# Conv branch interleaved with the latent-attention projection loop, conv taps on GpSimd

## The diff under test

The conv branch leaves its place behind attention. Its chunks are emitted inside the tile loop, two per tile: matmuls (`conv_pe`), a copy of the three products out of PSUM on VectorE (`conv_evac`), and the taps as separate multiplies and adds on GpSimd (`conv_pool`). Both chunks of a tile do their taps on GpSimd at the end of the loop body. The tap buffers `cxs` and `czb` are single. The piece for `lat` and the joined piece `uqkv` stay in their slots through the loop. The tile loop rotates over all 8 PSUM banks.

```diff
             pl.append(("lat", 8 * 672))
-            pl.append(("uq", 3 * 768))
-            pl.append(("ukv", 2 * 1024))
+            pl.append(("uqkv", 3 * 768 + 2 * 1024))
...
+    pieces["uqkv"] = np.concatenate([pieces["uq"], pieces["ukv"]], axis=1)
...
-    xcs = [units[0][0], units[1][0]]
-    d_xcs = [units[0][1], units[1][1]]
+    cxs, d_cxs = act_view(16, 2, F32, 512)
+    cgb, d_cgb = act_view(18, 2, F32, 512)
+    czb, d_czb = act_view(20, 2, F32, 512)
...
+    rot = {"i": 0, "n": 6}
...
+    def psum(hold=False):
+        i = rot["i"] % rot["n"]
         rot["i"] += 1
...
     npieces = len(plan) * ng
-    wstate = {"next_issue": 0, "next_use": 0}
-
-    def w_issue():
-        i = wstate["next_issue"]
-        if i >= npieces:
-            return
-        wstate["next_issue"] += 1
-        n, F = plan[i % len(plan)]
-        off = offs[i % len(plan)]
-        s = i % NSLOT
-        fw.dma("pool", s_w[s],
-               [lambda e, s=s, off=off, F=F: e.dma_start(out=wslot[s][:, 0:F], in_=ws_d[:, off:off + F])],
-               writes=[d_w[s]])
-
-    def w_get(name, hold=0):
+    wstate = {"next_issue": 0, "next_use": 0, "free": list(range(NSLOT)), "slot_of": {}, "held": {}}
+
+    def w_fill():
+        while wstate["free"] and wstate["next_issue"] < npieces:
+            i = wstate["next_issue"]
+            wstate["next_issue"] += 1
+            n, F = plan[i % len(plan)]
+            off = offs[i % len(plan)]
+            s_ = wstate["free"].pop(0)
+            wstate["slot_of"][i] = s_
+            fw.dma("pool", s_w[s_],
+                   [lambda e, s_=s_, off=off, F=F: e.dma_start(out=wslot[s_][:, 0:F], in_=ws_d[:, off:off + F])],
+                   writes=[d_w[s_]])
+
+    def w_get(name, keep=()):
         i = wstate["next_use"]
         wstate["next_use"] += 1
         n, F = plan[i % len(plan)]
         assert n == name, (n, name)
-        released = i - hold
-        while wstate["next_issue"] < min(npieces, released + NSLOT):
-            w_issue()
-        assert wstate["next_issue"] > i
-        s = i % NSLOT
-        return wslot[s], d_w[s], F
+        for hn in list(wstate["held"].keys()):
+            if hn not in keep:
+                hi = wstate["held"].pop(hn)
+                wstate["free"].append(wstate["slot_of"].pop(hi))
+        w_fill()
+        assert i in wstate["slot_of"], ("weight piece not issued (no free slot)", name)
+        wstate["held"][name] = i
+        s_ = wstate["slot_of"][i]
+        return wslot[s_], d_w[s_], F
...
-        wq, dwq, F = w_get("uq", hold=1)
-        wqv = wq[:, 0:F].rearrange("p (k n) -> p k n", k=3)
-        wk, dwk, F = w_get("ukv", hold=2)
-        wkv = wk[:, 0:F].rearrange("p (k n) -> p k n", k=2)
+        wqk, dwq, F = w_get("uqkv", keep=("lat",))
+        dwk = dwq
+        wqv = wqk[:, 0:2304].rearrange("p (k n) -> p k n", k=3)
+        wkv = wqk[:, 2304:4352].rearrange("p (k n) -> p k n", k=2)
...
-            tb_, d_tb = banks[6], d_bank[6]
+            tb_, d_tb = psum()
             tv = bview(tb_)
             for j in range(3):
                 op("pe", lambda e, j=j: e.transpose(out=tv[:, j, :], in_=qlb[:, j * 128:(j + 1) * 128], identity=identb[:]),
@@ -687,10 +696,10 @@
             op("dve", lambda e: e.tensor_tensor(out=lt5[:], in0=tv[:, 0:5, :],
                                                  in1=par[:, P_GQ:P_GQ + 5, None].broadcast_to([128, 5, 128]), op=ALU.mult),
                reads=[d_tb, d_par], writes=[d_lt5])
-            pq0, dpq0 = psum()
-            pq1, dpq1 = psum()
-            pk, dpk = psum()
-            pv, dpv = psum()
+            pq0, dpq0 = psum(hold=True)
+            pq1, dpq1 = psum(hold=True)
+            pk, dpk = psum(hold=True)
+            pv, dpv = psum(hold=True)
             for j in range(3):
                 op("pe", lambda e, j=j: e.matmul(pq0[:, 0:384], lhsT=lt5[:, j, :], rhs=wqv[:, j, 0:384],
                                                  start=(j == 0), stop=(j == 2)),
@@ -713,6 +722,8 @@
             b = tt % 2
             st = gi * TPG + tt
             pq0, dpq0, pq1, dpq1, pk, dpk, pv, dpv = T_.pop(tt)
+            for d_ in (dpq0, dpq1, dpk, dpv):
+                prelease(d_)
             rl_, d_rl_ = rl2[b], d_rl2[b]
             op("act", lambda e: e.activation(out=SQ[:, 0:4, :], in_=pq0[:, 0:384].rearrange("p (h d) -> p h d", h=4),
                                               func=AF.Square, scale=rl_[:, 0:1]),
@@ -770,8 +781,8 @@
         def late10(tt):
             st = gi * TPG + tt
             tsl = slice(tt * 128, (tt + 1) * 128)
-            tq, d_tq = banks[6], d_bank[6]
-            tk, d_tk = banks[7], d_bank[7]
+            tq, d_tq = psum()
+            tk, d_tk = psum()
             tqv, tkv = bview(tq), bview(tk)
             for h in range(NH):
                 op("pe", lambda e, h=h: e.transpose(out=tqv[0:96, h, :], in_=qf[:, h, :], identity=identb[:]),
@@ -786,51 +797,71 @@
                                                  scalar1=par[0:96, P_GKC:P_GKC + 1], scalar2=None, op0=ALU.mult),
                reads=[d_tk, d_par], writes=[d_KT[st]])
 
+
+        CV = {}
+
+        def conv_pe(c, keep):
+            wt, dw, F = w_get(f"conv{c}", keep=keep)
+            wv = wt[:, 0:F].rearrange("p (k i m) -> p k i m", k=8, i=3)
+            bks = [psum(hold=True), psum(hold=True), psum(hold=True)]
+            for i_, (pb_, dpb_) in enumerate(bks):
+                for k in range(8):
+                    op("pe", lambda e, k=k, i_=i_, pb_=pb_, wv=wv: e.matmul(pb_[:], lhsT=wv[:, k, i_, :], rhs=hT[:, k, :],
+                                                                           start=(k == 0), stop=(k == 7)),
+                       reads=[dw] + d_hT, writes=[dpb_], signal=(k == 7))
+            CV[c] = bks
+
+        def conv_evac(c):
+            (pxc, dpxc), (pgb, dpgb), (pgc, dpgc) = CV.pop(c)
+            for d_ in (dpxc, dpgb, dpgc):
+                prelease(d_)
+            b = c % 2
+            op("dve", lambda e: e.tensor_copy(out=cxs[:], in_=pxc[:]), reads=[dpxc], writes=[d_cxs])
+            if gi == 0:
+                op("dve", lambda e: e.memset(ub[b][:, 0:2], 0.0), writes=[d_ub[b]])
+            else:
+                op("dve", lambda e: e.tensor_copy(out=ub[b][:, 0:2], in_=carry[:, c, :]), reads=[d_carry[c]], writes=[d_ub[b]])
+            op("dve", lambda e: e.tensor_tensor(out=ub[b][:, 2:514], in0=pgc[:], in1=cxs[:], op=ALU.mult),
+               reads=[dpgc, d_cxs], writes=[d_ub[b]])
+            op("dve", lambda e: e.tensor_copy(out=sg[b][:], in_=pgb[:]), reads=[dpgb], writes=[d_sg[b]])
+
+        def conv_pool(c):
+            b = c % 2
+            cw0 = P_CW + c * 3
+            op("pool", lambda e: e.tensor_copy(out=carry[:, c, :], in_=ub[b][:, 512:514]), reads=[d_ub[b]], writes=[d_carry[c]])
+            op("pool", lambda e: e.tensor_tensor(out=czb[:], in0=ub[b][:, 0:512], in1=par[:, cw0:cw0 + 1].broadcast_to([128, 512]),
+                                                  op=ALU.mult), reads=[d_ub[b], d_par], writes=[d_czb])
+            for k_ in (1, 2):
+                op("pool", lambda e, k_=k_: e.tensor_tensor(out=cxs[:], in0=ub[b][:, k_:k_ + 512],
+                                                            in1=par[:, cw0 + k_:cw0 + k_ + 1].broadcast_to([128, 512]), op=ALU.mult),
+                   reads=[d_ub[b], d_par], writes=[d_cxs])
+                op("pool", lambda e: e.tensor_tensor(out=czb[:], in0=czb[:], in1=cxs[:], op=ALU.add),
+                   reads=[d_czb, d_cxs], writes=[d_czb])
+            op("pool", lambda e: e.tensor_tensor(out=convT[:, c, :], in0=sg[b][:], in1=czb[:], op=ALU.mult),
+               reads=[d_sg[b], d_czb], writes=[d_conv[c]])
+
+        CV_KEEP = ("lat", "uqkv")
+        rot["n"] = 8
+        rot["i"] = 0
         early1(0)
         early2(0)
         for tt in range(TPG):
             late6(tt)
+            conv_pe(2 * tt, CV_KEEP)
             if tt + 1 < TPG:
                 early1(tt + 1)
             late78(tt)
+            conv_evac(2 * tt)
+            conv_pe(2 * tt + 1, CV_KEEP)
             if tt + 1 < TPG:
                 early2(tt + 1)
             late9(tt)
+            conv_evac(2 * tt + 1)
             late10(tt)
+            conv_pool(2 * tt)
+            conv_pool(2 * tt + 1)
+        rot["n"] = 6
         checkpoint("m1")
-
-        def conv_chunk(c):
...
-            op("act", lambda e, b=b, pxc=pxc: e.activation(out=xcs[b][:], in_=pxc[:], func=AF.Copy), reads=[dpxc], writes=[d_xcs[b]])
...
-                op("dve", lambda e, b=b, c=c: e.tensor_copy(out=ub[b][:, 0:2], in_=carry[:, c, :]), reads=[d_carry[c]], writes=[d_ub[b]])
-            op("dve", lambda e, b=b, pgc=pgc: e.tensor_tensor(out=ub[b][:, 2:514], in0=pgc[:], in1=xcs[b][:], op=ALU.mult),
-               reads=[dpgc, d_xcs[b]], writes=[d_ub[b]])
-            op("dve", lambda e, b=b, c=c: e.tensor_copy(out=carry[:, c, :], in_=ub[b][:, 512:514]), reads=[d_ub[b]], writes=[d_carry[c]])
```

(59 more changed lines are left out.)

## What the kernel has to compute

```python
x = x + 0.5 * swiglu(rmsnorm(x, ffn1_norm), ffn1_w_gate, ffn1_w_up, ffn1_w_down)
h = rmsnorm(x, mix_norm)
proj = h @ w_in     # q_lat 384 | kv_lat 256 | k_rope 32 | xc 1024 | gB 1024 | gC 1024 | gate_logits 2048
...
q = (rmsnorm(q_lat, q_a_norm) @ w_uq).reshape(b, s, 8, 96)
c_kv = rmsnorm(kv_lat, kv_a_norm)
k_nope = (c_kv @ w_uk).reshape(b, s, 8, 64); v = (c_kv @ w_uv).reshape(b, s, 8, 64)
...                 # k = [k_nope, k_rope], rmsnorm per head, rope on the last 32 dims of q and k
y_a = causal_block_attention(q, k, v) @ w_proj_attn
u = gC * xc
up = jnp.pad(u, ((0, 0), (2, 0), (0, 0)))
z = conv_w[0] * up[:, :s] + conv_w[1] * up[:, 1:s + 1] + conv_w[2] * up[:, 2:s + 2]
y_b = (gB * z) @ w_proj_conv
gates = jax.nn.sigmoid(gate_logits + gate_bias)
x = x + (gates[..., :1024] * y_a + gates[..., 1024:] * y_b) @ w_out
x = x + 0.5 * swiglu(rmsnorm(x, ffn2_norm), ffn2_w_gate, ffn2_w_up, ffn2_w_down)
```

## Baseline

| | |
|---|---|
| time, median of 2 runs | 4120.36 us (4115.32 to 4125.41) |
| the profiled execution's own time | 4114.62 us |
| span of its slowest core | 4113.0 us |
| busy: PE, DVE, ACT, POOL | 3460.4, 1186.7, 1256.3, 418.7 us |
| chain that ended last | PE 68%, ACT 9%, DMA 8%, DVE 7%, issue 5%, POOL 2% |
| first group: first latent matmul (L660) starts | 170.06 us |
| first group: first attention matmul (L847) starts | 236.2 us |
| granted clock, 180 to 200, 200 to 220, 220 to 240 us | 0.83, 0.74, 0.57 |

### One profiled run, no edit

One profiled execution on the slowest core, in us unless ns is written; L12 is line 12 of the kernel. 1 busy time (PEld: TensorE's weight loads), 2 busy tenths in 40 slices (PEclk: granted clock), 3 DMA queues, 4 the chain that ended last, 5 costly groups with the idle time before them and its releaser, 6 DMA issues.

```text
span 4113.0 us, 50864 instructions; the slowest of 8 cores (4077.9 to 4113.0 us)
## 1 busy us (share of the span) xinstructions
PE 3460.4 (84%) x17504; PEld 1606.1 (39%) x17504; DVE 1186.7 (29%) x2282; ACT 1256.3 (31%) x2291; POOL 418.7 (10%) x813
## 2 busy tenths in 40 slices
PE   6778986889968898688997789969899588996889
PEld 3333433434333343343443334434344343443434
DVE  2252213432133211324122522134221342213321
ACT  2232213422145221372212322144221542215520
POOL 1110111001110011100110101110011100111000
PEclk9979997799979999789998799978999799997999
DMA  8556992568924689227895468925689146991367
GB/s 151 94 78 107 146 177 50 90 104 146 182 46 73 106 144 176 51 39 123 140 168 89 87 102 143 190 50 89 111 155 182 31 78 111 159 160 32 61 105 147
DMA packets 93082, 459.71 MB, mean 112 GB/s; under 512 B 9760, under 2 KB 9760, under 8 KB 81568
## 3 DMA queue, kind: packets, MB, share of 16 engines
q0 software_dynamic: 84096, 422.61, 62.1%
q1 hardware_dynamic: 8736, 33.85, 2.5%
HBM read 862.22 MB, written 16.78 MB: 214 GB/s over the span
## 4 chain that ended last, share of the span: by engine, by line
PE 68%; ACT 9%; DMA 8%; DVE 7%; issue 5%; POOL 2%; DVEq 0%; ACTq 0%; POOLq 0%; SPq 0%
PE bank L613 15%; PE bank L576 12%; PE bank L580 12%; PE bank L810 8%; DMA wslot<-ws 8%; PE bank L948 3%; PE bank L915 3%; PE bank L919 3%; ACT actT L851 3%; PE bank L870 2%; PE bank L907 2%; PE bank L847 2%; PE bank L911 2%; ACT junk L538 1%; ACT xn L548 1%
## 5 line engine op out<-in xcount | busy, mean ns | idle before, releaser
L576 PE MATMUL bank<-hT,wslot 128*128 128x512 bf16 x2816 | 679.7, 385 | 63.1 <-DMA wslot<-ws 36.8
L613 PE MATMUL bank<-wslot,actT 128*128 128x512 bf16 x2816 | 647.7, 393 | 51.9 <-DMA wslot<-ws 48.0
L580 PE MATMUL bank<-hT,wslot 128*128 128x512 bf16 x2816 | 665.4, 379 | 0.0
L508 POOL DMA_DIRECT2D wslot<-ws x584 | 309.0, 529 | 3205.9 <-PE bank L580 1160.0
L586 DVE TENSOR_TENSOR actT<-sg,bank 128x512 bf16<-128x512 f32 x352 | 242.2, 688 | 1048.2 <-PE bank L580 966.4
L584 ACT ACTIVATE sg<-bank 128x512 f32<-128x512 f32 x352 | 210.2, 597 | 983.7 <-PE bank L576 983.5
L613 PEld LDWEIGHTS bank<-wslot,actT 128*128 128x128 bf16 x2816 | 281.7, 101 | 405.4 <-issue 102.6
L576 PEld LDWEIGHTS bank<-hT,wslot 128*128 128x128 bf16 x2816 | 274.8, 99 | 411.3 <-issue 98.1
L580 PEld LDWEIGHTS bank<-hT,wslot 128*128 128x128 bf16 x2816 | 276.1, 98 | 334.9 <-issue 4.7
L851 ACT ACTIVATE actT<-bank,negM 128x512 bf16<-128x512 f32 (+3 forms) x640 | 349.0, 635 | 41.7 <-PE bank L847 17.5
L810 PE MATMUL bank<-hT,wslot 128*128 128x512 bf16 x1536 | 342.6, 387 | 0.0
(11 more groups left out here) (119 smaller groups left out, 2663.4 us busy)
## 6 DMA issues: line engine op xcount, KB each, us to landing
wslot<-ws POOLq DMA_DIRECT2D x360, 512.0 KB, 6.9
wslot<-ws POOLq DMA_DIRECT2D x64, 1408.0 KB, 19.6
wslot<-ws POOLq DMA_DIRECT2D x64, 896.0 KB, 9.3
wslot<-ws POOLq DMA_DIRECT2D x64, 768.0 KB, 8.9
xres<-x SPq DMA_DIRECT2D x8, 2048.0 KB, 24.2
wslot<-ws POOLq DMA_DIRECT2D x16, 1024.0 KB, 9.8
out<-xres SPq DMA_DIRECT2D x8, 2048.0 KB, 17.7
wslot<-ws POOLq DMA_DIRECT2D x8, 1344.0 KB, 20.5
```

Of the source, the lines that this page charges most:

```text
L508: [lambda e, s=s, off=off, F=F: e.dma_start(out=wslot[s][:, 0:F], in_=ws_d[:, off:off + F])],
L576: op("pe", lambda e, k=k, wv=wv, bg=bg: e.matmul(bg[:], lhsT=wv[:, 0, k, :], rhs=hT[:, k, :], start=(k == 0), stop=(k == 7)), reads=[dw] + ...
L580: op("pe", lambda e, k=k, wv=wv, bu=bu: e.matmul(bu[:], lhsT=wv[:, 1, k, :], rhs=hT[:, k, :], start=(k == 0), stop=(k == 7)), reads=[dw] + ...
L613: op("pe", lambda e, kk=kk, kc=kc, tt=tt, wv=wv, ab=ab: e.matmul(ab[:], lhsT=actT[:, kc, tt * 128:(tt + 1) * 128], rhs=wv[:, kk, :], start ...
```

## On the chip

Run time went up by 7.5%.

The changed kernel takes 7.5% longer: the ratio of the times is 1.0748, 95% interval 1.0729 to 1.0766, which on 4115 us is about 308 us. The profiled execution took 4431.28 us, with a span of 4429.7 us on its slowest core, against 4114.62 and 4113.0 us.

The account below looks back on a forecast made before the run. It took the tile loop as latency-bound, conv as TensorE-bound, and GpSimd's queue as closing a ring: 160 us a group instead of 111. Eight times 49 is 390 us, less up to 22, giving 4480 us, range 4330 to 4640.

Parts of the forecast that it names:

- A turn is about 38 us: GpSimd's queue in the tile loop: rotary, evacuation, taps, weight DMA and matmuls in a row, about 38 us against TensorE's 16.
- I estimate 1.0 us for a 512-element tap operation, 1.2 with the handover: Conv taps on GpSimd, estimated from 454 ns for 128 elements and 639 ns for 256; eleven operations make 13 us.
- make 160 us instead of 111: Per group, tile loop with conv inside: three turns, 21 us before and 25 after make 160 us, against 111 before.
- The start: Tile loop ahead of the first odd-chunk turn in each group: forecast 21 us.
- the three turns: Tile loop, three passes per group from one odd chunk's matmuls to the next, each about 38 us; 114 in all.
- the end: After the last turn of a group, 25 us, because attention's exp tiles share memory with the tap buffer `czb`.
- The 111 us: Time per group before the change: tile loop 66 us and conv branch 43 us, together given as about 111.
- the 49: Forecast growth per group of loop and attention's start, 160 us instead of 111; eight times 49 is 390 us.
- That attention's exp tiles share memory with a tap buffer: At attention's start, exp tiles share memory with `czb`; given as the reason for 25 us after the last turn.
- gives back up to 22 us: TensorE's wait for the conv products (`convT`) ends, giving back up to 22 us in all.
- The sum, 4480 us: Whole kernel: eight times 49, 390 us more, less up to 22 us given back, makes about 4480 us.
- Filling the holes with conv matmuls could save 20 to 40 us a group if nothing else held them up: TensorE's waits in the tile loop, mainly before head-normed tiles' two transposes, filled with conv matmuls: saves 20 to 40 us a group.

## Afterwards

### Why the prediction was right, and where it was off

The main cause of the 7.5%: the taps stand on GpSimd, ahead of the weight DMAs in the same in-order queue, while two of the four weight slots are held. TensorE waits 287.5 us for conv weights, and the tile loop grows from 65.9 to 140.1 us a group, while only 42.8 us of conv leave their old place. With the taps alone put back on VectorE the kernel took 1.008 times the time of before, so 275 to 295 of the 308 us come with the taps on GpSimd. With only the weight DMA moved ahead of the taps 206 to 237 us came back, and the loop fell to 110.4 us a group. The rest lies at the start of attention: with only attention's exp tiles moved off the tap buffer 69 to 85 us came back, and the loop stayed at 141.1. These two edits were not run together, and no run changed the number of held slots: that they are part of the cause is read from the order of the issues.

- "A turn is about 38 us", from the end of one odd chunk's matmuls to the end of the next, with taps, weight DMA and matmuls in a row: right. The mean of 24 turns on one core was 39.1 us; two in the first group of another core were 42.0 and 41.3. The taps were done 24.6 to 25.1 us after the odd chunk's matmuls (24 forecast), and 7.2 us in the mean passed until the next odd chunk's matmuls started (7 to 9 forecast for the DMA). These took 7.2 us in the mean instead of 5: in the first turn 24 matmuls took 5.3 us ahead of the wait, at a granted clock of 1.00, and 7.6 behind 12.7 us of idle time, at 0.50 for the first 5 us. That term was 2 us too small.
- "I estimate 1.0 us for a 512-element tap operation, 1.2 with the handover", from GpSimd's durations at 128 and 256 elements: the multiply by a broadcast column took 1.04 us, the ones with two full inputs 1.27 us, and two taps in a row start 1.0 to 1.4 us apart. The Trainium skill, GPSIMD Engine Reference, section Engine selection, has two-input elementwise work about twice as slow there as on VectorE; here 1.27 us on GpSimd stands against 0.69 us for a product of the same size on VectorE, 1.8 times, so the trace agrees.
- The loop and what it does to attention's start were to "make 160 us instead of 111": loop plus the stall ahead of attention took 152.7 us a group instead of 108.7, so 44 us and not 49, 352 us in eight groups. The start was 20.9 us (21 forecast) and the three turns 117.4 (114). The term that was too large is the end, forecast as 25 us behind the last turn: the last tile has no early2 to wait for, so its q and k work ran while TensorE waited for the last weights, and 14.4 us were left, 1.8 to attention's first matmul and 12.6 of stall. The 111 us were 2 us too many as well (the terms given, 66 and 43, add up to 109). So errors of both signs partly cancel in the 49, by luck.
- That attention's exp tiles share memory with a tap buffer: right. With the exp tiles moved away attention fell from 62.3 to 51.7 us a group, and the kernel by 69 to 85 us.
- That the end of the wait for the conv products "gives back up to 22 us": right, TensorE's wait for them fell from 22.3 us to nothing, and the merged projections by 3.0 us a group.
- The sum, 4480 us, lies about 50 us over the 4427 to 4431 us of the changed kernel: 40 us of it are the 5 us a group of the loop, the rest small differences in the stages behind it.
- "Filling the holes with conv matmuls could save 20 to 40 us a group if nothing else held them up": not shown, and too bright. With interleaved chunks and no taps on GpSimd, loop and conv took 105.3 us against 108.7, and attention took 5.7 us longer. The conv matmuls stood next to the waits ahead of the transposes, not in them. With the odd chunk's matmuls moved into them the loop took 104.5 us, and the kernel 0.995 times the time of before. By the trace VectorE, busy for 16.4 of 25 us and waiting in its order for GpSimd and TensorE, then paced the loop; no run took that away.

Moving the taps was no relief either: with conv back behind attention and the taps on GpSimd the kernel was 220 us slower than before, since each chunk took 8.1 us, with the single tap buffer handed back and forth between VectorE and GpSimd, where its matmuls take 5.3.

### What to carry to other kernels

An engine that issues the weight DMAs is part of every prefetch: before work is put on it, look at what stands behind that work in its queue and at how many free buffers are left to cover it. GpSimd was busy for 10% of the span and looked free, but with 14 us of taps per tile ahead of one DMA each turn took 11 to 16 us longer than with the DMA ahead of them. For work moved into holes, follow one turn of the loop through each engine's order: independent matmuls fill a wait only if they stand in front of it, and even then the gain can be small (0.8 us a group here), as the order on another engine may set the pace.

### What was not expected of the hardware

- On GpSimd an elementwise operation on 128x512 f32 took 1.04 us when one input was a broadcast column and 1.27 us with two full inputs.
- The two DMAs issued back to back at 216.4 us took 9.1 us until the first matmul could start on the first piece, with 143 to 151 GB/s moved in most of the stretch; in 17 of the 24 turns on that core it was 6.5 to 6.7 us, counted from the end of the taps. The Trainium skill, DMA: Bandwidth & Descriptors, section Anatomy of one DMA, gives 2.0 us plus bytes over 436 GB/s for a DMA issued from GpSimd; an estimate from it is 3.8 us for a piece of 768 KB, or 5.6 us for the twice as many bytes that are read. The measured median from issue to landing was 8.2 us over all conv pieces, and the measurement decides. These pieces are read as f32 and cast to bf16 on the way.
- Behind 12.7 us in which TensorE ran nothing the granted clock was 0.50 for the first 5 us of matmuls and 0.99 after that, so 24 matmuls took 7.6 us instead of 5.3. This wait cost its own 12.7 us and 2.3 us more.
